# Layout and request size of the expert weight loads in a one-core hybrid decoder layer

## The diff under test

Row p*8+k of w_gate or w_up (p*4+k of w_down) now lies on partition p, 16 KB in a row per partition and matrix, where before each half matrix had its own 128 groups of four (down: two) rows. The two units of one matrix lie side by side in one buffer of 16 KB per partition (WP, VP), except units 1 and 3, the gate of the odd expert, and the gate units of odd turns. In turns 2 to 13 such a pair is fetched by one request of 2 MB, issued at the place of its second unit and after the release of that one; all other units are still fetched as 1 MB. The gather and the transposes of the hidden rows pick columns at stride 8 and 4 where they did at 4 and 2, and the counts of the semaphore waits follow.

```diff
--- before.py
+++ after.py
@@ -38,6 +38,8 @@
 ODD_OWN = (0, 1, 2)
 TWO_HOMES = ODD_OWN + EVEN_OWN
 RUN_AHEAD = 6
+TAIL_OF = {0: 2, 4: 6, 5: 7, 8: 10, 9: 11}
+JOINED = range(2, TURNS - 2)
 
 
 def prologue_units():
@@ -105,7 +107,13 @@
             return ctx.enter_context(nc.semaphore(name))
 
 
-        W = [sb(f"W{slot}", [P, UW]) for slot in range(RING)]
+        WP = {v: sb(f"WP{v}", [P, 2 * UW]) for v in TAIL_OF}
+        W = [None] * RING
+        for head, tail in TAIL_OF.items():
+            W[slot_of(BASE + head)] = WP[head][:, 0:UW]
+            W[slot_of(BASE + tail)] = WP[head][:, UW:2 * UW]
+        for v in (1, 3):
+            W[slot_of(BASE + v)] = sb(f"WS{v}", [P, UW])[:]
         X = sb("X", [P, TT, D])
         Hn = sb("Hn", [P, TT, D])
         G2 = sb("G2", [P, D])
@@ -160,14 +168,16 @@
         diag = MOD[:, D:2 * D].rearrange("p (n q) -> p n q", n=N_DIFF * TT)
 
 
-        V = [sb(f"V{n}", [P, UW]) for n in range(len(EVEN_OWN) + 1)]
+        VP = {v: sb(f"VP{v}", [P, 2 * UW]) for v in EVEN_OWN[0:2]}
+        V = [VP[v][:, 0:UW] for v in EVEN_OWN[0:2]] + [VP[v][:, UW:2 * UW] for v in EVEN_OWN[0:2]]
+        V += [sb("V4", [P, UW])[:]]
         H3 = sb("H3", [P, 3, TT, D], bf16)
         XT = sb("XT", [P, DC, 2 * SLOTS])
         SG = sb("SG", [P, FC, 2 * SLOTS])
         HT = sb("HT", [P, FC, 2 * SLOTS])
         ST = sb("ST", [P, 2, SEQ], f32r)
         OH = sb("OH", [P, 2, TT, 2 * SLOTS], bf16)
-        V += [sb("V5", [P, UW]), Hn[:].rearrange("p t d -> p (t d)")]
+        V += [sb("V5", [P, UW])[:], Hn[:].rearrange("p t d -> p (t d)")]
         GU = sb("GU", [P, 2 * FF])
         YH = sb("YH", [P, D], f32r)
         YL = sb("YL", [P, D], f32r)
@@ -301,15 +311,31 @@
 
             return own_in[v] if in_own(odd, v, p) else unit_in[slot_of(BASE + v)]
 
+        def joined(turn, v):
+
+            return turn in JOINED and any(v in pair for pair in TAIL_OF.items()) and not (turn % 2 and v in ODD_OWN)
+
+        def landings(turn, v):
+
+            tails = tuple(TAIL_OF.values())
+            return sum(in_own(t % 2, v, 0) == in_own(turn % 2, v, 0) and not (v in tails and joined(t, v))
+                       for t in range(turn + 1))
+
         def unit_arrived(eng, i, odd, v, p):
 
-            if in_own(odd, v, p):
-                eng.wait_ge(own_in[v], i * 16 + 16)
-            elif p == 0 and v in TWO_HOMES:
-                eng.wait_ge(unit_in[slot_of(BASE + v)], i * 16 + 16 * uses_of(BASE + v))
-            else:
-                fills = uses_of(BASE + v) + odd + TURNS * p - (TURNS // 2 if v in TWO_HOMES else 0)
-                eng.wait_ge(unit_in[slot_of(BASE + v)], i * 32 + 16 * fills)
+            if p:
+                first = uses_of(BASE + v) - 1 + max(landings(TURNS - 2 + t, v) for t in range(2) if not in_own(t, v, 0))
+                eng.wait_ge(unit_in[slot_of(BASE + v)], i * 32 + 16 * (first + TURNS * (p - 1) + odd + 1))
+                return
+            before = 0 if in_own(odd, v, 0) else uses_of(BASE + v) - 1
+            if isinstance(i, int):
+                eng.wait_ge(landing(odd, v, 0), 16 * (before + landings(2 * i + odd, v)))
+                return
+            if joined(2 + odd, v) and v not in TAIL_OF:
+                v -= 2
+                before = 0 if in_own(odd, v, 0) else uses_of(BASE + v) - 1
+            first, step = landings(2 + odd, v), landings(4 + odd, v) - landings(2 + odd, v)
+            eng.wait_ge(landing(odd, v, 0), i * (16 * step) + 16 * (before + first - step))
 
         def both_used(eng, units):
 
@@ -320,10 +346,15 @@
 
             if u < 4:
                 w = (w_gate, w_up)[u // 2]
-                v = w.rearrange("l e (h p k) f -> h (l e) p (k f)", p=P, h=2)[u % 2]
+                v = w.rearrange("l e (p h k) f -> h (l e) p (k f)", p=P, h=2)[u % 2]
             else:
-                v = w_down.rearrange("l e (h p k) f -> h (l e) p (k f)", p=P, h=2)[u - 4]
+                v = w_down.rearrange("l e (p h k) f -> h (l e) p (k f)", p=P, h=2)[u - 4]
             return v[bass.ds(e, 1)].rearrange("a p f -> (a p) f")
+
+        def two_units_source(e, u):
+
+            w = (w_gate, w_up, w_down)[u // 2]
+            return w.rearrange("l e (p k) f -> (l e) p (k f)", p=P)[bass.ds(e, 1)].rearrange("a p f -> (a p) f")
 
 
         @block.sync
@@ -368,13 +399,17 @@
             def fetch(v, odd, e, p=0):
                 sp.dma_start(home(odd, v, p)[:], unit_source(e, v // 2)).then_inc(landing(odd, v, p), 16)
 
+            def fetch_two(v, odd, e):
+                tile = VP[v] if in_own(odd, v, 0) else WP[v]
+                sp.dma_start(tile[:], two_units_source(e, v // 2)).then_inc(landing(odd, v, 0), 16)
+
             def ready_at_first(v, odd):
 
                 if not in_own(odd, v, 0):
                     wait_reader(BASE + v - RING)
                 elif not odd:
                     sp.wait_ge(pt_mm, PAIRS)
-                    if v > EVEN_OWN[1]:
+                    if v % 2:
                         sp.wait_ge(pv_mm, PAIRS)
                         sp.wait_ge(gained, 2)
                 elif v == ODD_OWN[0]:
@@ -387,11 +422,16 @@
             def load_unit(turn, v):
 
                 user = turn - (2 if v in TWO_HOMES else 1)
+                if joined(turn, v) and v in TAIL_OF:
+                    return
                 sp.wait_ge(unit_used[v % 2], UPE * user + v // 2 + 1)
-                fetch(v, turn % 2, 2 * turn + v % 2)
+                if joined(turn, v):
+                    fetch_two(v - 2, turn % 2, 2 * turn + v % 2)
+                else:
+                    fetch(v, turn % 2, 2 * turn + v % 2)
 
             def first_pass():
-                for v in range(UPT):
+                for v in (0, 1, 2, 3, 4, 5, 6, 7, 8, 10, 9, 11):
                     ready_at_first(v, 0)
                     fetch(v, 0, v % 2)
                 for v in EVEN_OWN + ODD_OWN:
@@ -1498,10 +1538,9 @@
                     if turn == 2 or p:
                         pe.wait_ge(yl_ready, n - 1)
                     for k in range(DC):
-                        first = k // 4 * FF + k % 4
                         for t in range(TT):
                             for part in range(3):
-                                last = nc.tensor.matmul(PS[:, 2 + k // 4, k % 4 * P:(k % 4 + 1) * P], H3[:, part, t, first:first + FF - 3:4],
+                                last = nc.tensor.matmul(PS[:, 2 + k // 4, k % 4 * P:(k % 4 + 1) * P], H3[:, part, t, k:k + D - 7:8],
                                                         OH[:, buf, t, :], start=(t == 0 and part == 0),
                                                         stop=(t == TT - 1 and part == 2))
                         if k % 4 == 3:
@@ -1510,8 +1549,8 @@
                 def turn_over_half(up, done):
 
                     for k in range(FC):
-                        first = up * FF + k // 2 * 2 * P + k % 2
-                        last = nc.tensor.transpose(PS[:, up, k * P:(k + 1) * P], GU[:, first:first + 2 * P - 1:2], ident[:])
+                        first = up * FF + k
+                        last = nc.tensor.transpose(PS[:, up, k * P:(k + 1) * P], GU[:, first:first + FF - 3:4], ident[:])
                     last.then_inc(done, 1)
 
                 def transpose_gate(n):
```

## The computation

```python
def hier_moe(h, w_group, b_group, w_expert, b_expert, w_gate, w_up, w_down):
    ...                      # top-1 group, top-2 experts in it, gates (N, 32)
    def expert(acc, prm):
        wg, wu, wd, gt = prm
        hid = jax.nn.silu(h @ wg) * (h @ wu)
        return acc + gt[:, None] * (hid @ wd), None

    out, _ = lax.scan(expert, jnp.zeros_like(h), (w_gate, w_up, w_down, gates.T))
    return out
```

## Where the time went without the edit

| quantity | value |
|---|---|
| time, median of 3 runs | 651.78 us (650.05 to 652.13) |
| time of the profiled execution | 649.09 us |
| its span | 647.3 us |
| granted TensorE clock, mean | 0.985 of full speed |
| TensorE matmul busy | 613.4 us (95%) |
| TensorE weight load busy | 320.6 us (50%) |
| VectorE, ScalarE, GpSimd busy | 163.0, 131.7, 67.2 us |
| DMA, mean over the span | 385 GB/s, 249.23 MB in 44812 packets |
| main load queue (q1) | 244.33 MB, 92.6% of 16 engines |
| DMA in the slices from 226 to 615 us | 420 to 423 GB/s |

### One profiled run, no edit

The page is one execution under the profiler, slowest core; times in us unless marked ns, Lnnn a source line. Parts: engine busy times, 40 slices in busy tenths (PEclk is TensorE's granted clock), DMA queues, the critical chain, the costliest instruction groups (busy, mean ns, idle before and its releaser), DMA issues.

```text
span 647.3 us, 8581 instructions
## 1 busy us (share of the span) xinstructions
PE 613.4 (95%) x3449; PEld 320.6 (50%) x3451; DVE 163.0 (25%) x274; ACT 131.7 (20%) x289; POOL 67.2 (10%) x154
## 2 busy tenths in 40 slices
PE   5999999999989999999999899999999999998984
PEld 5886686544574453544535354353543535344331
DVE  3644477960762100001000010100001000010104
ACT  4111333450541111111111111111111111111122
POOL 4800030032002110101101010110101101000000
PEclk9899999999969999999999999999999999999998
DMA  8999999699647999999999999999999999999991
GB/s 313 346 369 362 410 402 389 245 426 420 257 174 307 420 421 421 419 420 423 421 422 421 421 423 422 421 422 421 421 421 422 422 421 421 422 420 421 420 383 68
DMA packets 44812, 249.23 MB, mean 385 GB/s; under 512 B 5266, under 2 KB 5326, under 8 KB 18158
## 3 DMA queue, kind: packets, MB, share of 16 engines
q1 hardware_dynamic: 42304, 244.33, 92.6%
q0 software_dynamic: 1008, 3.31, 1.4%
q10 hardware_dynamic: 1470, 1.22, 0.6%
HBM read 247.78 MB, written 1.07 MB: 384 GB/s over the span
## 4 chain that ended last, share of the span: by engine, by line
PE 65%; DMA 21%; DVE 10%; ACT 2%; issue 1%; SPq 0%; DVEq 0%; ACTq 0%
PE PS L1573 26%; DMA W<-in_w_up_dram 19%; PE PS L1588 11%; PE PS L1504 5%; PE PS L1245 5%; DVE MOD L830 4%; PE PS L1289 3%; PE PS L1546 3%; PE PS L1406 3%; PE PS L1283 2%; PE PS L1514 2%; DMA W<-in_w_ada_dram 2%; PE PS L1603 1%; DVE S L908 1%; DVE S L928 1%
## 5 line engine op out<-in xcount | busy, mean ns | idle before, releaser
L1573 PE MATMUL PS<-W,XT 128*64 128x512 f32 x832 | 200.1, 595 | 8.8 <-DMA W<-in_w_up_dram 8.3
L1573 PEld LDWEIGHTS PS<-W,XT 128*64 128x64 f32 x832 | 64.3, 137 | 110.6 <-issue 108.2
L1116 DVE COPY XT<-PS 128x512 f32<-128x512 f32 x16 | 11.1, 691 | 234.3 <-PE PS L1504 234.3
L1588 PE MATMUL PS<-V,HT 128*64 128x512 f32 x256 | 56.7, 595 | 0.9 <-DVE XT L1116 0.9
L1100 DVE SCALAR_TENSOR_TENSOR YL<-PS,gcol,YH 128x1024 fp32r<-128x1024 f32 x15 | 19.3, 1284 | 143.9 <-ACT YH L741 143.9
L1504 PEld LDWEIGHTS PS<-OH,H 128*128 128x128 bf16 x768 | 43.8, 114 | 12.2 <-issue 12.2
L1588 PE MATMUL PS<-W,HT 128*64 128x512 f32 x224 | 49.6, 595 | 0.0
L1504 PE MATMUL PS<-OH,H 128*128 128x128 bf16 x768 | 46.2, 220 | 0.0
L830 DVE SCALAR_TENSOR_TENSOR MOD<-W,cS,MOD 128x2048 f32<-128x2048 f32 x16 | 37.5, 2346 | 12.0 <-DMA W<-in_w_ada_dram 11.5
L741 ACT ACTIVATE YH<-PS,gcol 128x1024 fp32r<-128x1024 f32 x15 | 16.7, 1113 | 97.8 <-PE PS L1588 97.8
L1588 PEld LDWEIGHTS PS<-V,HT 128*64 128x64 f32 x256 | 18.2, 137 | 34.9 <-issue 34.9
(11 more groups left out here) (229 smaller groups left out, 586.6 us busy)
## 6 DMA issues: line engine op xcount, KB each, us to landing
W<-in_w_up_dram SPq DMA_DIRECT2D x64, 1024.0 KB, 18.2
W<-in_w_gate_dram SPq DMA_DIRECT2D x40, 1024.0 KB, 19.4
V<-in_w_down_dram SPq DMA_DIRECT2D x32, 1024.0 KB, 18.2
W<-in_w_down_dram SPq DMA_DIRECT2D x32, 1024.0 KB, 20.4
W<-in_w_ada_dram SPq DMA_DIRECT2D x16, 1024.0 KB, 8.2
V<-in_w_gate_dram SPq DMA_DIRECT2D x16, 1024.0 KB, 22.0
W<-in_w_in_dram SPq DMA_DIRECT2D x12, 1024.0 KB, 7.8
W<-in_w_ada_dram SPq DMA_DIRECT2D x16, 512.0 KB, 5.1
```

The lines of the kernel that those rows point to most:

```text
L1573: last = nc.tensor.matmul(PS[rows, u // 2, :], XT[:, k, rows], home(odd, unit_of(u, which), p)[:, q * FF:(q + 1) * FF], start=(k == 0), st ...
L1588: last = nc.tensor.matmul(PS[rows, 2 + q % 2, :], HT[:, k, rows], home(odd, unit_of(u, which), p)[:, q * FF:(q + 1) * FF], start=(k == 0), ...
```

## Forecast, written ahead of the run

The prediction took the weight stream, with its time per byte and holes, to bound the expert stage: 651.8 us less 6 for larger packets plus 3 for holes in turn 0 gives 648.8 us, range 643.5 to 655.5.

## Timing with the edit

Slower: a run takes 1.2% more time than it did.

The kernel became slower: 658.26 us (median of 4 runs, 657.38 to 660.02) against 650.91 us, a ratio of 1.0121 with a 95% interval of 1.0098 to 1.0144. The profiled execution took 660.02 us, its span is 658.3 us.

The account below looks back on a forecast made before the run.

Parts of the forecast that it names:

- What bounds the stage: Expert stage: bound by the weight stream, not TensorE; 12 units need about 29.9 us against TensorE's 27.09 us per turn.
- a longer turn of TensorE would be hidden: Gather and transposes: wider strides lengthen only TensorE's turn, which has room up to the stream's; no cost counted.
- the last turns would end on a load: Last two turns: fetched as before, so the tail stays and ends on a load; no change counted.
- The gain of the larger packets: Joined pairs, 54 in all: 144 fewer packets each, 0.135 us per pair, 7.3 us in sum, counted as 6 us.
- The holes of turn 0: Turn 0: queue refills as buffers come free; 1.5 us lost at the gate units, another 1.5 us at the down units.
- After that the backlog outlasts the later issue, since each turn adds 2.7 us to it.: Turns after turn 0: waiting requests grow 2.7 us per turn, so later issue opens no further hole; no cost counted.
- The rivals named in the prediction: 421 GB/s is a memory limit, or 16 KB rows split into 8 KB packets: 654.8 us; slower by over 0.3%: 0.28.

## Review

### Why the prediction was wrong

The prediction was 648.8 us and faster; the kernel took 658.26 us against 650.91 us and was slower, outside the range of 643.5 to 655.5 us.

**The main cause.** The kernel is slower because the up units, which have a single set of buffers, are now asked for only after the second unit of their pair has been used. In the turns up to the end of the run-ahead (the first turns, in which gate and down units are fetched a turn before their own) this lets the load queue run dry near 405 us: from 370 to 420 us it moves 352 GB/s where the 100 us after it move 427, which is 8.8 us of the weight stream. With this later place alone, in 1 MB requests, the kernel took 658.45 us; with the up pairs alone joined 658.36 us; with none joined 650.69 us, as before the change (650.53 us). With only the up units of turns 2 to 8 asked for late it took 658.58 us, with only those of turns 9 to 13 it took 651.02 us. The faster stream of the joined requests does not show in the total: the joined kernel has the larger hole of the two (352 GB/s from 370 to 420 us; 370 with the late 1 MB requests).

**What bounds the stage: right in the main.** The prediction said that the weight stream and its holes set the end, and that a longer turn of TensorE would be hidden. With the layout alone and no pair joined, turns without a wait took 27.43 us (222.67 to 250.10 us in its chain) instead of 27.09, and the time was unchanged (650.69 us against 650.53). It also said that the last turns would end on a load, as before. In the execution profiled after, the last wait for a load ended at 571.1 us, and from there the chain was TensorE's own: after a hole of this size the end lies close to both limits.

**The gain of the larger packets: right in kind, too large.** The prediction took 15 ns per packet and 36.4 ps per byte from two stretches of the trace before, had 7.3 us from them for 54 joined pairs, and counted 6 us. After, the main load queue from 480 to 540 us (packets, MB, share of 16 engines), which answers to the first of the two stretches that it used,

```profile
q1 hardware_dynamic: 2198, 25.64, 101.0%
```

gives 60 x 16 x 1.010 / 2198 = 441 ns for 11665 B on average, where the two numbers give 440 ns. So the packets are of 16 KB where a request is joined, as assumed, and the two numbers held for their mean time. The stream went from 421 or 422 to 426 or 427 GB/s, 1.2%. On the 12 turns of 12 units of which some are joined, 144 x 2.49 = 358 us, that is an estimate of 4.3 us, not 6.

**The holes of turn 0: about right.** The prediction gave 3 us, in two equal holes, to a queue that refills with less in hand while it follows TensorE's releases. At the gate requests, from 197 to 209 us, the rate was 261 GB/s against 364 before, 2.9 us, of which some 1.0 us is left as a hole once the later beginning of 1.9 us is taken off. At the down requests, from 215 to 225 us, it was 327 GB/s against 419, 2.2 us. With only the gate and down pairs joined the kernel took 651.99 us (650.69 without), so that gain and holes of those 30 pairs cancelled, as far as can be measured.

**The step that failed** is the sentence "After that the backlog outlasts the later issue, since each turn adds 2.7 us to it." (The backlog is what stands in the load queue, asked for and not yet moved; 29.9 less 27.09 is 2.8 us, which changes nothing.) Two things are wrong in it.

First, the backlog grows only while TensorE is not held up by the stream. The up units have no second buffer, so a late request is a late landing, and the wait moves ahead of the first half of up. The first such wait in the chain ended at 284.9 us, where before it ended at 340.3 us. From the end of the wait to the last release of an up buffer it was then 9.7 us (373.4 to 383.1), where before it was 3.8 us (370.2 to 374.0): six microseconds less in the queue at the next up request, 1.7 of them by the lower clock after a wait (the same 16 matmuls took 5.35 us instead of 3.65).

Secondly, the loader's order isn't the same in all turns. After turn 6 the run-ahead of the gate and down units ends, and the loader passes over the three gate and four down units of turn 7, which it has asked for already. In this execution it asked for 9 MB (22.1 us of stream at 427 GB/s) in the 31.2 us from the up requests at 351.93 us to those at 383.15, and for 8 MB (19.7 us) in the 27.4 us up to the next, where a full turn is 12 MB. The kernel before had the same gaps in its requests and bridged them with what stood in the queue. The change had taken that, and since SyncE issues the loads in order, the down pairs, whose buffers were free, stood behind the waiting up pairs: the down matmuls that had last used those buffers ended at 395.9 us, and the pairs were issued at 411.38 us. That the late requests are the cause is shown by the runs; that the units passed over in turn 7 and the order of issue are its second condition is read from these timelines, and no kernel with another order of the loads was run.

The whole of the profiled pair, by the bytes moved: from 192 to 260 us the rate was 351 GB/s against 380 before, 29 x 68 / 424 = 4.7 us, in which lie the later beginning of turn 0 (first load of the stage at 199.07 us, before 197.15: 1.9 us) and the two early holes. From 370 to 420 us it was 352 against 422 before the change, 70 x 50 / 427 = 8.2 us. The faster stream in the rest of 260 to 620 us gave back 110 x 5 / 426 + 100 x 5 / 427 + 100 x 3 / 424 = 3.2 us. That makes 9.7 of the 11.0 us. The 1.9 us are no part of the loss in the medians as far as the runs show: with the layout alone that load stood at 199.48 us and the median was that of before. The rest of 1.3 us isn't assigned.

The rivals named in the prediction (no gain from packets, holes left) were not what happened either; the packets did gain. The way to the slower side was a third and larger hole, which a look at the load queue's timeline around 370 to 400 us of the kernel before would have shown: its four gate loads there take 18.96 us to issue and nothing else is asked for.

### What to carry to other kernels

When two loads are joined, the first waits for the release of the second, and its consumer for the landing of both. Where the buffers are single, price that as depth taken from the queue, and compare it with the thinnest place of the load order (a start, an end of run-ahead, a change of period), not with a typical turn. Join only units that have a second buffer or that are released together, and when a stream at its limit has one slice below it, look there first.

### What the runs showed of the hardware

A 16 KB piece per partition moves as one packet (54 joined pairs took 7777 packets off the count) and costs less per byte than two of 8 KB, but little: the stream rose from 421 or 422 GB/s to 426 or 427, 1.2%, in the mix of this kernel. A core alone drew 427 GB/s from memory. The Trainium skill, HBM Reference, section Specifications (TRN2), gives about 425 GB/s for a core that streams alone, bounded by its DMA engines; by that the traces agree (421 before, 427 after).

The gather's weight loads, 128 columns of bf16, took 113 ns (median) at a stride of 4 elements and 143 ns at 8, while the transposes' f32 loads did not change between strides of 2 and 4 (209 and 210 ns). The Trainium skill, SBUF — State Buffer, section "Door 1: The DMA port swizzle", says that SBUF is read in lines of 16 bytes and that two accesses per line are needed for the full rate. The bf16 loads, which went from two to one per line, agree; the f32 loads, which did so as well, don't show it. The same note counts strides up to 4 fp32 or 8 bf16 elements as free: with that the f32 loads agree, and the bf16 loads at a stride of 8 (143 ns) do not.

A wait of 2.0 us ahead of up, after which the matmuls at 373.51 us took 5.35 us instead of 3.65, came with a granted clock of 0.72 in the six microseconds from 373 us, a part of them at 1.2 instead of 2.4 GHz:

```profile
373.00:379.00 6.00, 5.49 (x17) 1.98 (x18) 0.00 (x0) 0.00 (x0) 0.00 (x0) 0.72 0.99 421
```

The longest wait for the up units before the change was 1.4 us, and the same 16 matmuls took 3.65 us after it. The length of the wait does not decide it alone: in the same execution after the change, waits of 1.99 and 1.85 us that ended at 314.4 and 343.9 us were followed by 3.65 us, and one of 1.98 us that ended at 571.1 us again by 5.35 us. So a late load can cost TensorE time beyond the wait itself, here 1.7 us in two of six waits.
